# Gated merge jobs of two branches placed between the head steps of attention

## The edit

The 24 (layer 0) and 16 (layer 1) jobs of branches 0 and 1, whose inputs stand when the hg mixer has ended, are issued in attention, one job behind the TensorE work of each step. Their four 2 MB weight items come before those of the gd projection in the ring, and the branch weights have places of their own. Attention gives up its second pair of score banks and moves the transposed probabilities, so that the jobs have two banks of PSUM. GpSimd adds up the two branches in attention and stores the six (four) tiles of sums to memory (`m_part`), as their place is needed by the gd mixer, which waits for the stores; the merge stage loads them back and adds branches 2 and 3. Some semaphore counts are renumbered. Parts of the diff that only renumber them or count the loads of branch weights are left out.

```diff
@@ -157,6 +157,9 @@
+EARLY, LATE = (0, 1), (2, 3)
...
@@ -179,16 +182,12 @@
                 self.proj_end[L, g] = self.proj
+                if g == "at":
+                    self.merges(L, EARLY)
...
             self.item(L, "gdwork")
-            for n in range(4):
-                for half in range(2):
-                    self.item(L, "merge", n, half)
-                    for i in out_tiles(L):
-                        self.job(L, "merge", n, half, i)
-                        self.job(L, "branch", n, half, i)
-                    self.free(L, "merge", n, half)
+            self.merges(L, LATE)
...
@@ -197,6 +196,15 @@
+    def merges(self, L, branches):
+        for n in branches:
+            for half in range(2):
+                self.item(L, "merge", n, half)
+                for i in out_tiles(L):
+                    self.job(L, "merge", n, half, i)
+                    self.job(L, "branch", n, half, i)
+                self.free(L, "merge", n, half)
...
@@ -310,6 +318,7 @@
         x_end = dram("x_end", [TOK, D])
+        m_part = [dram(f"m_part{L}", [out_toks[L], D]) for L in range(DEPTH)]
...
@@ -460,23 +469,30 @@
                 sp.dma_start(dst, src).then_inc(sem(f"slot{slot_of(n)}_loaded"), 16)
-                if key == (L, "merge", 0, 1):
+                if key == (L, "merge", 1, 0):
+                    for r in range(4):
+                        load_branch(sp, L, r // 2, r % 2)
+                elif key == (L, "merge", 2, 1):
...
                         gd_load_sp(sp, L, i)
-                if key[1] == "merge":
-                    for r in {0: [], 1: [0, 1]}.get(2 * key[2] + key[3], [2 * key[2] + key[3]]):
-                        load_branch(sp, L, r // 2, r % 2)
-        def w_branch(half):
-            return T[:, D * half:D * half + D].rearrange("p (k c) -> p k c", k=2)
+                    for half in range(2):
+                        load_branch(sp, L, 2, half)
+                elif key[1:3] == ("merge", 3):
+                    load_branch(sp, L, 3, key[3])
+        def w_branch(n, half):
+            home = regC if n == 1 else T
+            return home[:, D * half:D * half + D].rearrange("p (k c) -> p k c", k=2)
         def load_branch(sp, L, n, half):
-            if n == 0:
+            if n in EARLY:
+                sp.wait_ge(sem("yT"), ended("yT", L, "hg") + 1)
+            elif n == 2:
...
                 sp.wait_ge(sem("jobs_done"), plan.job_no[L, "branch", n - 1, half, NT - 1])
-            sp.dma_start(w_branch(half), A["w_branch"][L, n].rearrange("(k p) n -> p k n", p=P)[:, :, SLOTW * half:SLOTW * half + SLOTW]).then_inc(sem(f"branch{half}_loaded"), 16)
+            sp.dma_start(w_branch(n, half), A["w_branch"][L, n].rearrange("(k p) n -> p k n", p=P)[:, :, SLOTW * half:SLOTW * half + SLOTW]).then_inc(sem(f"branch{2 * (n == 1) + half}_loaded"), 16)
...
@@ -1270,6 +1290,14 @@
+        M_early = regB[:, 0:6144].rearrange("p (t c) -> p t c", t=NT)
+        ME_early = [regB[:, 6144 + 512 * b:6656 + 512 * b] for b in range(2)]
+        MP_early = [regC[:, 2048 + 512 * b:2560 + 512 * b] for b in range(2)]
+        def m_stored(L):
+            return 16 * (2 * mid_before(L) + len(out_tiles(L)))
...
@@ -1280,6 +1308,17 @@
             ins.then_inc(sem("roped"), 1)
+            nt = len(out_tiles(L))
+            for r, (n, half, i) in enumerate(merge_keys(L, EARLY)):
+                if n == 0:
+                    continue
+                pool.wait_ge(sem("merge_prod"), merge_before(L) + r + 1)
+                cols = M_early[:, i, SLOTW * half:SLOTW * half + SLOTW]
+                ins = nc.gpsimd.tensor_tensor(cols, cols, MP_early[r % 2], ALU.add)
+                ins.then_inc(sem("merge_sum"), 1)
+                if half:
+                    pool.wait_ge(sem("merge_sum"), before(L, "merge_sum") + r + 1 - 2 * nt)
+                    pool.dma_start(m_part[L][tok_tile(i - out_tiles(L)[0]), :], M_early[:, i, :]).then_inc(sem("m_moved"), 16)
...
@@ -1304,7 +1343,7 @@
                     dve.wait_ge(sem("at_pv"), before(L, "at_pv") + m - 1)
-                nc.vector.tensor_copy(a_pt[m % 2][:, 0:w], psum[:, 6:8, :].rearrange("p b c -> p (b c)")[:, 0:w]).then_inc(sem("at_pt"), 1)
+                nc.vector.tensor_copy(a_pt[m % 2][:, 0:w], psum[:, 4:6, :].rearrange("p b c -> p (b c)")[:, 0:w]).then_inc(sem("at_pt"), 1)
...
@@ -1315,11 +1354,20 @@
+            def product(r):
+                n, half, i = merge_keys(L, EARLY)[r]
+                dve.wait_ge(sem("merge_gate"), merge_before(L) + r + 1)
+                dve.wait_ge(sem("jobs_done"), plan.job_no[L, "branch", n, half, i])
+                if n and r - 2 >= 2 * len(out_tiles(L)):
+                    dve.wait_ge(sem("merge_sum"), before(L, "merge_sum") + r - 1 - 2 * len(out_tiles(L)))
+                dst = MP_early[r % 2] if n else M_early[:, i, SLOTW * half:SLOTW * half + SLOTW]
+                nc.vector.tensor_tensor(dst, ME_early[r % 2], ps(7), ALU.mult).then_inc(sem("merge_prod"), 1)
...
                     w = CTX if i < CT else TOK
-                    b = 2 + 2 * (m % 2)
+                    b = 2
...
@@ -1330,13 +1378,15 @@
                     finish(m - 2)
+                if m < len(steps):
+                    product(m)
...
             if hg_state_only(L):
-                act.wait_ge(sem("zeros_set"), L + 1)
+                act.wait_ge(sem("bd_zero"), 4 * L + 2)
...
@@ -1351,13 +1401,17 @@
                 w = CTX if i < CT else TOK
-                b = 2 + 2 * (m % 2)
+                b = 2
...
                                      accum_out=small[:, A_SUM + 4 * i + h:A_SUM + 4 * i + h + 1]).then_inc(sem("at_exp"), 1)
+                act.wait_ge(sem("jobs_done"), plan.job_no[(L, "merge") + merge_keys(L, EARLY)[m]])
+                if m >= 2:
+                    act.wait_ge(sem("merge_prod"), merge_before(L) + m - 1)
+                nc.scalar.activation(ME_early[m % 2], ps(6), ACT.Sigmoid).then_inc(sem("merge_gate"), 1)
...
@@ -1372,12 +1426,28 @@
+            def merge_job(r):
+                n, half, i = merge_keys(L, EARLY)[r]
+                wm, wb = wait_item(pe, L, "merge", n, half), w_branch(n, half)
+                if r:
+                    pe.wait_ge(sem("merge_gate"), merge_before(L) + r)
+                for k in range(KB):
+                    ins = nc.tensor.matmul(ps(6), hT[:, k, tok_tile(i)], wm[:, k, :], start=(k == 0), stop=(k == KB - 1))
+                ins.then_inc(sem("jobs_done"), 1)
+                pe.wait_ge(sem(f"branch{2 * n + half}_loaded"), branch_loads(L, n))
+                if r:
+                    pe.wait_ge(sem("merge_prod"), merge_before(L) + r)
+                for k in range(2):
+                    ins = nc.tensor.matmul(ps(7), yT[:, 2 * n + k, tok_tile(i)], wb[:, k, :], start=(k == 0), stop=(k == 1))
+                ins.then_inc(sem("jobs_done"), 1)
...
                     i, h = steps[m]
-                    rows, b = slice(64 * (h // 2), 64 * (h // 2) + 64), 2 + 2 * (m % 2)
-                    if m >= 2:
-                        pe.wait_ge(sem("at_exp"), before(L, "at_exp") + m - 1)
+                    rows, b = slice(64 * (h // 2), 64 * (h // 2) + 64), 2
+                    if m >= 1:
+                        pe.wait_ge(sem("at_exp"), before(L, "at_exp") + m)
...
@@ -1387,7 +1457,7 @@
                     for c in range(CT if i < CT else NT):
-                        ins = nc.tensor.transpose(psum[:, 6 + c // 4, P * (c % 4):P * (c % 4) + P], a_px[(m - 1) % 2][:, P * c:P * c + P], ident)
+                        ins = nc.tensor.transpose(psum[:, 4 + c // 4, P * (c % 4):P * (c % 4) + P], a_px[(m - 1) % 2][:, P * c:P * c + P], ident)
...
@@ -1400,6 +1470,8 @@
                     ins.then_inc(sem("at_pv"), 1)
+                if m < len(steps):
+                    merge_job(m)
...
@@ -1584,6 +1656,7 @@
             dve.wait_ge(sem("gd_pads"), before(L, "gd_pads") + 1)
+            dve.wait_ge(sem("m_moved"), m_stored(L))
...
@@ -1701,6 +1774,8 @@
         def gd_conv_act(act, L, f):
+            if f == 0:
+                act.wait_ge(sem("m_moved"), m_stored(L))
...
@@ -1991,12 +2066,18 @@
-        def merge_keys(L):
-            return [(n, half, i) for n in range(4) for half in range(2) for i in out_tiles(L)]
+        def merge_keys(L, branches):
+            return [(n, half, i) for n in branches for half in range(2) for i in out_tiles(L)]
+        def late_keys(L):
+            return [(len(merge_keys(L, EARLY)) + r, key) for r, key in enumerate(merge_keys(L, LATE))]
...
+            for i in out_tiles(L):
+                pool.dma_start(M[:, i, :], m_part[L][tok_tile(i - out_tiles(L)[0]), :]).then_inc(sem("m_moved"), 16)
...
@@ -2019,7 +2099,7 @@
         def merge_before(L):
-            return L * len(merge_keys(0))
+            return L * len(merge_keys(0, EARLY + LATE))
...
@@ -2028,10 +2108,9 @@
                 nc.scalar.activation(GROW[:, w, s, 512 * jj:512 * jj + 512], ps(4 + q % 2), ACT.Copy).then_inc(sem("row_evac"), 1)
```

(40 more changed lines are left out.)

## What the kernel has to compute

```python
def merge_branches(h, ys, w_branch, w_merge, w_out):
    m = jax.nn.sigmoid(h @ w_merge[0]) * (ys[0] @ w_branch[0])
    for n in range(1, N_BRANCHES):
        m = m + jax.nn.sigmoid(h @ w_merge[n]) * (ys[n] @ w_branch[n])
    return m @ w_out

def sdpa_block(qb, k, v):
    s = jnp.einsum('bhgtd,bhsd->bhgts', qb, k).astype(F32) * (HEAD_DIM ** -0.5)
    p = jax.nn.softmax(s, axis=-1).astype(v.dtype)
    return jnp.einsum('bhgts,bhsd->bhgtd', p, v)

def token_mixer(h_ctx, h_lat, p, lb_f, lb_b, cos, sin, need_ctx):
    ...
    ya_c, ya_l = retention_mixer(pc, pl, cos, sin, p['ret_norm_g'], need_ctx)
    yb_c, yb_l = hgrn2_mixer(pc, pl, lb_f, lb_b, p['hg_norm_g'], need_ctx)
    yc_c, yc_l = gqa_mixer(pc, pl, cos, sin, p['at_q_norm_g'], p['at_k_norm_g'], need_ctx)
    yd_c, yd_l = gdn_mixer(pc, pl, p['gd_conv_w'], p['gd_a_log'], p['gd_dt_bias'], p['gd_norm_g'], need_ctx)
    y_lat = merge_branches(h_lat, (ya_l, yb_l, yc_l, yd_l), p['w_branch'], p['w_merge'], p['w_out'])
    ...
```

## Where the time went without the edit

| | us |
|---|---|
| median of 3 runs (3975.0 to 3983.58) | 3977.59 |
| profiled execution, its own time | 3977.6 |
| profiled execution, span | 3975.3 |
| TensorE busy in the span | 3299.3 (83%) |
| VectorE busy | 842.5 (21%) |
| ScalarE busy | 692.3 (17%) |
| GpSimd busy | 574.4 (14%) |
| mean granted clock of TensorE, share of full speed | 0.872 |

### Its profile

How to read it: one execution, slowest core, us unless ns; L and a number is a source line. 1 busy time by engine, 2 the same in 40 slices (tenths; PEclk the granted TensorE clock), 3 DMA queues, 4 the chain that set the end, 5 groups by cost and what they waited for, 6 DMA issues and landing times.

```text
span 3975.3 us, 40802 instructions
## 1 busy us (share of the span) xinstructions
PE 3299.3 (83%) x17118; PEld 1701.1 (43%) x17118; DVE 842.5 (21%) x1871; ACT 692.3 (17%) x1251; POOL 574.4 (14%) x832
## 2 busy tenths in 40 slices
PE   5997789848899997799998696799378999577775
PEld 2454467437444443333333454466164444222221
DVE  1003432343200004201110203432532001300001
ACT  2113321411200025000000313323211003100001
POOL 0100400211101100112221010500221110111111
PEclk8998756978899998899999898758677999799998
DMA  9010000360211114699998111000122111799997
GB/s 369 32 54 11 1 0 22 119 197 9 91 40 40 52 43 169 258 387 385 385 387 306 68 45 36 1 1 0 26 65 80 73 65 48 274 397 404 405 403 281
DMA packets 231593, 599.34 MB, mean 151 GB/s; under 512 B 47404, under 2 KB 56448, under 8 KB 231328
## 3 DMA queue, kind: packets, MB, share of 16 engines
q1 hardware_dynamic: 199328, 543.23, 35.7%
q0 software_dynamic: 18304, 51.00, 4.4%
q10 hardware_dynamic: 13824, 3.15, 0.4%
HBM read 566.40 MB, written 30.93 MB: 150 GB/s over the span
## 4 chain that ended last, share of the span: by engine, by line
PE 72%; DMA 10%; DVE 7%; ACT 5%; SPq 3%; issue 1%; POOL 1%; ACTq 0%; DVEq 0%; POOLq 0%
PE psum L2259 16%; PE psum L2111 14%; PE psum L701 12%; DMA ring<-w_exp_down 7%; PE psum L2143 4%; PE psum L2114 3%; PE psum L697 3%; PE psum L1382 2%; PE psum L1400 2%; SPq L503 2%; PE psum L1390 1%; PE psum L1185 1%; PE psum L925 1%; PE psum L555 1%; PE psum L1924 1%
## 5 line engine op out<-in xcount | busy, mean ns | idle before, releaser
L2111 PE MATMUL psum<-ring,hy 128*128 128x512 f32 x1280 | 562.4, 592 | 0.0
L2259 PE MATMUL psum<-ring,regA 128*32 128x256 f32 (+1 forms) x3072 | 460.2, 506 | 58.5 <-DMA ring<-w_exp_up 35.6
L701 PE MATMUL psum<-ring,hy 128*128 128x512 f32 (+3 forms) x1312 | 471.0, 522 | 23.4 <-ACT regA L734 20.1
L2259 PE MATMUL psum<-hy,regA 128*32 128x256 f32 (+1 forms) x3072 | 443.0, 494 | 51.3 <-DMA hy<-w_exp_gate 31.5
L2111 PEld LDWEIGHTS psum<-ring,hy 128*128 128x128 f32 x1280 | 243.2, 190 | 306.1 <-issue 306.1
L701 PEld LDWEIGHTS psum<-ring,hy 128*128 128x128 f32 x1312 | 253.8, 197 | 238.6 <-issue 199.2
L2259 PEld LDWEIGHTS psum<-ring,regA 128*32 128x32 f32 (+1 forms) x3072 | 152.8, 126 | 346.0 <-issue 235.8
L2259 PEld LDWEIGHTS psum<-hy,regA 128*32 128x32 f32 (+1 forms) x3072 | 152.2, 124 | 340.9 <-issue 254.0
L2016 POOL TENSOR_TENSOR regA<-regA,regB 128x512 f32<-128x512 f32 x60 | 75.7, 1261 | 609.2 <-DVE regB L2068 609.2
L2035 ACT ACTIVATE regB<-psum 128x512 f32<-128x512 f32 x80 | 47.8, 597 | 632.9 <-PE psum L2111 632.9
L2355 DVE TENSOR_TENSOR regA<-regA,psum 128x512 f32<-128x512 f32 (+1 forms) x48 | 27.3, 597 | 597.8 <-PE psum L2259 597.8
(11 more groups left out here) (410 smaller groups left out, 3591.8 us busy)
## 6 DMA issues: line engine op xcount, KB each, us to landing
hy<-w_exp_gate SPq DMA_DIRECT2D x60, 2048.0 KB, 13.0
ring<-w_exp_down SPq DMA_DIRECT2D x60, 2048.0 KB, 11.2
ring<-w_exp_up SPq DMA_DIRECT2D x32, 2048.0 KB, 12.5
hy<-w_exp_up SPq DMA_DIRECT2D x32, 2048.0 KB, 16.9
ring<-w_ada SPq DMA_DIRECT2D x24, 2048.0 KB, 9.8
ring<-w_merge SPq DMA_DIRECT2D x16, 2048.0 KB, 9.5
ring<-w_in SPq DMA_DIRECT2D x12, 2048.0 KB, 8.8
T<-w_branch SPq DMA_DIRECT2D x16, 512.0 KB, 3.6
```

The source lines that it names most:

```text
L701: ins = nc.tensor.matmul(psum[:, n % 2, a:b], hT[:, k, tok_tile(j)], wt[:, k, a:b], start=(k == 0), stop=(k == KB - 1))
L2111: ins = nc.tensor.matmul(ps(r % 2), hT[:, k, tok_tile(i)], wm[:, k, :], start=(k == 0), stop=(k == KB - 1))
L2259: ins = nc.tensor.matmul(psum[cn * g:cn * g + cn, bank + j, 0:width], x[:, 4 * hf + k, c0:c0 + cn], w[:, k, width * g:width * g + width], ...
```

## A guess before measuring

The prediction took TensorE to bound the kernel where the change acts, at about half clock in attention. Its terms, 3978 - 108 - 6 + 5 + 8, gave about 3877 us; it predicted 3875 us, range 3850 to 3920.

## On the chip

The kernel now needs 2.5% less time.

The kernel became faster: 3878.11 us (median of 4 runs, 3871.5 to 3888.08) against 3979.78 us (4 runs), a ratio of 0.9754, 95% interval [0.9734, 0.9774], 101.7 us less. The profiled execution took 3888.1 us with a span of 3886.3 us, at the upper end of its runs, so the two traces differ by 89.0 us and not by 101.7.

A forecast was written before the change was run, and what follows sets the result against it.

The forecast's parts named there:

- the moved jobs are no gain by themselves: Merge stretches of both layers: they lose about 347 us of jobs, and attention gains the same if its clock is full.
- The size of the clock's gain: Attention's own matmuls at full clock: 123 us become about 63, 100 become about 52, together 108 us less.
- the turns and the gd projection: Work behind attention, entered at half clock before the change: perhaps 6 us more gained.
- Why full clock was expected: Merged attention steps: two thirds to three quarters dense job; late layer 1 keeps nine tenths clock with TensorE seven tenths busy.
- Sigmoid and table loads: Attention steps: the maximum, exponential and sigmoid chain with two 1.28 us table loads, about 6 us, hides behind an 8.6 us job.
- Stores and reloads of the sums: Between attention and merge: the transfers should hide; ten loads issued by GpSimd ahead of its merge rows add 5 us together.
- The clock dips: Attention, while the two kinds of work alternate: put at 5 to 10 us, entered as 8 in the sum.

## Review

### Why the prediction was right

**The cause.** The kernel became 101.7 us faster by the medians because attention's own matmuls run at 2.4 instead of 1.2 GHz once a dense job stands between every two head steps. Before, attention of layer 0 had TensorE busy for 99% of the stretch at a granted clock of 0.51; after, it is 1.00. Attention's own part of a step went from 6.8 to 3.6 us, and attention without the moved jobs takes 107.5 us less in both layers by the traces. With the same jobs in attention as one block behind the steps the kernel took 3990.8 us, slower than before (ratio 1.0035), with the steps at 0.51 again. With that block and two unused contraction steps behind each head step it took 3939.7 us, 51.1 us less for doing more, and a 64x512 pass of the scores fell from 1138 to 641 ns.

**That the moved jobs are no gain by themselves.** It was said that the merge stretches lose about 347 us and attention gains the same. The 24 and 16 jobs take 206.0 and 137.3 us, 343.3 together and 8.6 us each in attention as in the merge stretch. Held.

**The size of the clock's gain.** 108 us was worked out, by scaling the two attention stretches from half to full clock, and 6 us more for the turns and the gd projection behind them, 114 together. The traces show 107.5 us with the turns in it, and 0.6 us in the first 96 matmuls of the two projections: 23.24 us before and 23.16 after in layer 0, 23.72 and 23.23 in layer 1. The mechanism held and the size was 6 us too high. One reason can be seen: a step's own part shrank to 0.54 of its length (6.78 to 3.63 us) and not to 0.51.

**Why full clock was expected.** It was expected because the dense job is most of a merged step, and because a late stretch had TensorE busy in seven tenths and still had nine tenths of the clock. The first reason came true, and less would have done: with two unused contraction steps, 1.9 us in a step of 5.35, the clock was 1.00 too. The second was no evidence, as the busy share did not tell the level here: attention before was busy in every microsecond of this stretch and had 0.50.

```profile
524.00:644.00 120.00, 120.00 (x384) 86.27 (x385) 41.87 (x77) 19.66 (x46) 0.00 (x0) 0.50 0.00 1
```

The Trainium skill (TensorE: Matmul & The Clock Gate, "What's actually happening") has it that the array is throttled by default and activity releases it. The trace agrees in the release, as attention went from 0.51 to 1.00 with the dense jobs in it. But what the profile records as busy did not release it in the 120 us above, which hold score matmuls, transposes and products with the values alone. Which of these three kinds keeps the clock down was not separated.

**Sigmoid and table loads.** They were said to hide behind a job of 8.6 us. TensorE was busy for 267.0 of 267 us with two table loads of 1.28 us each in a step, one for the sigmoid and one for the exponential. Held. The Trainium skill (ScalarE: Activation LUTs, "What ACT_TABLE_LOAD costs") puts about 1283 ns on the load itself, and the trace agrees.

**Stores and reloads of the sums.** They were said to hide, with 5 us for issuing the loads ahead of the rows that GpSimd prepares for the merge. The merge stretch shows TensorE busy for 206.6 of 207 us, so nothing waits for the data. The issue is seen in the timelines of layer 0, the first matmul for these rows in the kernel before and then the same place after:

```profile
1023.89 2.03 PE L2101 MATMUL psum<-regB,cst 128*128 128x512 f32 x4 [1.69 <-POOL regB L2004]
```

```profile
1175.48 3.21 POOL L2080 DMA_DIRECT2D regA<-m_part  x6 [24.62 <-ACT hy L1014]
...
1178.71 2.05 POOL L2085 TENSOR_TENSOR regB<-cst,modv 128x512 f32<-128x512 f32 x2
...
1179.91 4.78 PE L2177 MATMUL psum<-regB,cst 128*128 128x512 f32 x6 [5.14 <-POOL regB L2085]
```

Six loads hold GpSimd for 3.2 us, and TensorE idles for 5.1 us where it idled for 1.7. In layer 1 four loads hold it for 2.2 us, and the idle time is 4.1 us after 1.7. The stretch to the first merge job grew by 4.2 and 2.3 us, 6.5 us together. The loads themselves are 5.4 us, near the forecast; the term was 1.5 us too small, in part because the row matmuls behind the longer idle time of layer 0 are slower as well (0.80 us each in the six above at a granted clock of 0.60, 0.51 us each in the four before at 1.00).

**The clock dips.** They were put at 8 us for the alternation of the two kinds of work, and there were none (1.00 in both layers). This made up for the 6 us by which the clock's gain was put too high.

**What was not forecast.** The gd mixers took 9.0 us longer in the trace after (658.4 to 667.4 us in both layers). Their code is the same but for a wait on the stores, and the trace shows no instruction that waited for them. Three other kernels with the same wait took 660.7 us (the jobs as one block), 656.1 (with two unused contraction steps added to each head step) and 651.5 (with four). So the wait isn't shown to cost anything. The granted clock in the gd mixer of layer 0 wanders between 0.5 and 1.0 from one stretch of 20 us to the next in both traces; whether chance in it is all of the 9.0 us stays open.

**Where luck helped.** The terms added up to 101 us less, and the medians differ by 101.7. The two traces differ by 89.0 us only, with the gd mixers 9.0 us longer in the later one, and single executions of the new kernel lie between 3871.5 and 3888.1 us. The mechanism and the main term are borne out; that the median of 3878.1 us came within 4 us of the forecast of 3875 owes something to misses that cancelled and to the spread of the runs.

### What to carry to other kernels

A stage that is fully busy can still be at half speed: read the granted clock of the stretch beside the busy share, and the length of one instruction of a shape that also occurs elsewhere. If a stage of small matmuls and transposes sits at 0.5 while a later stage has dense matmuls whose inputs are ready, it is worth trying to deal the dense ones out one by one between the small ones. Moved as a block they brought nothing here. To find out quickly whether a stage has this to give, add a few dense matmuls that nobody reads to each of its steps. If the kernel gets faster, or loses less than their length, look at the length of a single pass of the stage's own matmuls: where it fell, it was the clock, and where it stayed, idle time was filled.

### What the runs showed of the hardware

- Work that nobody uses made the kernel faster: two 128x512 contraction steps behind each head step, 1.9 us of matmuls in a step, took the step from 6.78 to 5.35 us and the kernel from 3990.8 to 3939.7 us.
- With scores (64x512 passes), transposes (128x128) and products with the values (128x64) alone, the granted clock was 0.51 in layer 0 and 0.52 in layer 1, with TensorE busy for 99% and 98% of the stretches. With dense 128x512 matmuls between them it was 1.00 in layer 0, with 1.9 us of them in a step of 5.35 us as with 8.6 us in a step of 12.2.
- Half clock doesn't double every length in the profile: the 64x512 pass went from 641 to 1138 ns (1.78 times), the 128x64 pass from 269 to 408 ns (1.52 times), while the step's own part nearly doubled (3.6 to 6.8 us). The recorded passes overlap: twelve of 269 ns stand in 1.45 us, twelve of 408 ns in 2.66 us, 1.83 times.
- A load of an activation table held ScalarE for 1.28 us. It began 0.02 us behind the activation before it (the sigmoid of 659.65 ends at 660.25, the load begins at 660.27), and where the next activation was ready, that began 0.01 us behind the load (load at 1014.44, activation at 1015.73 in the kernel before).
